# Combining norms: row sum from an addition's accumulator, squares on ScalarE, gain and bias rows two tiles behind

## The diff under test

In a norm that combines, the second addition also gives out its row sum (`accum_out`), and one small multiply makes of it minus the mean; `bn_stats` and `bn_aggr` are left out there. ScalarE passes over the tile with `Square`, with minus the mean as bias, and its accumulated output is the sum of squares; it writes the squares over the weighed expert row, which nobody reads any more. The square root takes 1/1024 as its scale. The gain and bias rows of tile t-2 are now applied in VectorE's loop behind the sums of tile t, and those of the last two tiles behind the loop, ahead of VectorE's evacuations. Every second evacuation of PSUM goes to VectorE in the norm that combines and transposes; before, ScalarE had all eight. Norms without `combine` run as before.

```diff
--- before.py
+++ after.py
@@ -1182,7 +1182,7 @@
         weighted, stats, roots, scales, normed, turned, step, loaded, prepared, out_v, out_a, highs, lows, aside = (
             sem(x) for x in ("weighted", "stats", "roots", "scales", "normed", "turned", "step", "loaded", "prepared",
                              "out_v", "out_a", "highs", "lows", "aside"))
-        summed = sem("summed")
+        summed, centred, squared = (sem(x) for x in ("summed", "centred", "squared"))
         ctx = ExitStack()
         bn = self.sbuf(ctx, "bn", [P, n, 12])
         mv = self.sbuf(ctx, "mv", [P, n, 4])
@@ -1191,7 +1191,7 @@
         if combine:
             Y, weight, YT = combine if len(combine) == 3 else (*combine, self.sbuf(ctx, "y", [P, n, 2, DM]))
         items = [(k, part) for part in range(len(turn["parts"])) for k in range(KD)] if turn else []
-        by_dve = [finish is None and k % 2 == 0 for k, _ in items]
+        by_dve = [(finish is None or combine is not None) and k % 2 == 0 for k, _ in items]
         count = [sum(1 for j in range(i + 1) if by_dve[j] == by_dve[i]) for i in range(len(items))]
 
         def evac(eng, i):
@@ -1231,7 +1231,10 @@
                         order.done(dve.scalar_tensor_tensor(out=src, in0=src, scalar=ALPHA, in1=YT[:, t, 0, :],
                                                             op0=ALU.mult, op1=ALU.add))
                         order.done(dve.scalar_tensor_tensor(out=src, in0=YT[:, t, 1, :], scalar=weight[:, t, 1:2],
-                                                            in1=src, op0=ALU.mult, op1=ALU.add))
+                                                            in1=src, op0=ALU.mult, op1=ALU.add,
+                                                            accum_out=mv[:, t, 2:3]))
+                        dve.tensor_scalar(mv[:, t, 0:1], mv[:, t, 2:3], -1.0 / DM, None, ALU.mult).then_inc(centred, 1)
+                        return
                     for c in range(2):
                         ins_ = dve.bn_stats(bn[:, t, 6 * c:6 * c + 6], src[:, c * BANK:(c + 1) * BANK])
                     order.done(ins_)
@@ -1247,9 +1250,16 @@
                     ins_ = dve.reciprocal(inv[:, t, 0:1], mv[:, t, 3:4])
                     if kind == "ln":
                         order.done(ins_)
-                        ins_ = dve.scalar_tensor_tensor(out=inv[:, t, 1:2], in0=mv[:, t, 0:1], scalar=-1.0,
+                        ins_ = dve.scalar_tensor_tensor(out=inv[:, t, 1:2], in0=mv[:, t, 0:1], scalar=1.0 if combine else -1.0,
                                                         in1=inv[:, t, 0:1], op0=ALU.mult, op1=ALU.mult)
                     ins_.then_inc(scales, 1)
+
+                def finish_rows(t):
+                    if t == 0:
+                        dve.wait_ge(loaded, 16 * len(loads))
+                    dve.wait_ge(turned if turn else normed, t + 1)
+                    order.done(dve.tensor_tensor(tiles[t][1], tiles[t][1], finish[0], ALU.mult))
+                    order.done(dve.tensor_tensor(tiles[t][1], tiles[t][1], finish[1], ALU.add))
 
                 def lower(i):
                     dve.wait_ge(highs, i + 1)
@@ -1262,11 +1272,16 @@
                     statistics(t)
                     if t >= 1:
                         scale(t - 1)
+                    if combine and t >= 2:
+                        finish_rows(t - 2)
                     if t == 1 and turn and "prepare" in turn:
                         dve.wait_ge(loaded, 16 * len(loads))
                         turn["prepare"](dve, order)
                         dve.sem_inc(prepared, 1)
                 scale(n - 1)
+                if combine:
+                    finish_rows(n - 2)
+                    finish_rows(n - 1)
                 for i in range(len(items)):
                     if by_dve[i]:
                         evac(dve, i)
@@ -1275,12 +1290,9 @@
                 if turn and "XS" in turn:
                     lower(len(items) - 2)
                     lower(len(items) - 1)
-                if finish:
-                    dve.wait_ge(loaded, 16 * len(loads))
+                if finish and not combine:
                     for t in range(n):
-                        dve.wait_ge(turned if turn else normed, t + 1)
-                        order.done(dve.tensor_tensor(tiles[t][1], tiles[t][1], finish[0], ALU.mult))
-                        order.done(dve.tensor_tensor(tiles[t][1], tiles[t][1], finish[1], ALU.add))
+                        finish_rows(t)
 
             @block.scalar
             def _(act):
@@ -1306,8 +1318,15 @@
                 for t in range(n):
                     if combine and t + 1 < n:
                         weigh(t + 1)
-                    act.wait_ge(stats, t + 1)
-                    act.activation(mv[:, t, 3:4], mv[:, t, 1:2], ACT.Sqrt, bias=eps_t[:, :]).then_inc(roots, 1)
+                    if combine:
+                        act.wait_ge(centred, t + 1)
+                        act.activation(YT[:, t, 0, :], tiles[t][0], ACT.Square, bias=mv[:, t, 0:1],
+                                       accum_out=mv[:, t, 1:2]).then_inc(squared, 1)
+                        act.wait_ge(squared, t + 1)
+                    else:
+                        act.wait_ge(stats, t + 1)
+                    act.activation(mv[:, t, 3:4], mv[:, t, 1:2], ACT.Sqrt, bias=eps_t[:, :],
+                                   scale=1.0 / DM if combine else 1.0).then_inc(roots, 1)
                     if t >= 1:
                         normalise(t - 1)
                 normalise(n - 1)
```

## The computation

```python
# layer_norm, called on H after each sublayer (reference.py)
def layer_norm(x, g, b):
    xf = x.astype(jnp.float32)
    mu = jnp.mean(xf, -1, keepdims=True)
    var = jnp.mean(jnp.square(xf - mu), -1, keepdims=True)
    return ((xf - mu) * lax.rsqrt(var + LN_EPS) * g + b).astype(x.dtype)
...
    for i in range(DEPTH):
...
        h = layer_norm(alpha * h + y, ln_g[i, 0], ln_b[i, 0])
        y = hier_moe(h, moe_w_group[i], moe_w_expert[i], moe_w_gate[i], moe_w_up[i], moe_w_down[i])
        h = layer_norm(alpha * h + y, ln_g[i, 1], ln_b[i, 1])
```

## Where the time went without the edit

| | before |
|---|---|
| timed, median of 3 | 4187.75 us |
| profiled execution, its own time | 4191.66 us |
| span of the profile | 4189.9 us |
| VectorE busy | 2606.3 us (62%) |
| ScalarE busy | 2211.5 us (53%) |
| TensorE busy (matmul) | 3484.8 us (83%) |
| 841 to 890 us (`m0_ln`): VectorE, ScalarE, TensorE busy | 31.80, 21.09, 7.52 us |
| 1772 to 1807 us (`m1_ln`): VectorE, ScalarE busy | 26.37, 11.48 us |
| one 128x1024 pass in the norms: scaling on ScalarE, addition on VectorE | 1.15 us, 1.22 to 1.28 us |
| one table load of ScalarE | 1.28 us |

### Its profile

The page is one execution under the profiler, slowest core; times in us unless marked ns, Lnnn a source line. Parts: engine busy times, 40 slices in busy tenths (PEclk is TensorE's granted clock), DMA queues, the critical chain, the costliest instruction groups (busy, mean ns, idle before and its releaser), DMA issues. The chain is left out here.

```text
span 4189.9 us, 51108 instructions
## 1 busy us (share of the span) xinstructions
PE 3484.8 (83%) x17534; PEld 2845.6 (68%) x17534; DVE 2606.3 (62%) x3467; ACT 2211.5 (53%) x2784; POOL 579.4 (14%) x264
## 2 busy tenths in 40 slices
PE   6779999837979999756988777999797987859987
PEld 5767777636757777534888555888675777548865
DVE  3659999844559999786455555444344564555545
ACT  2539998733449999665344442333233444534433
POOL 0005433400005334300002110000000010300000
PEclk9879999968979999888999768999998988779998
DMA  3039999821049999784110000111121210012222
GB/s 103 19 133 398 419 419 412 338 80 43 24 152 416 418 416 416 321 331 195 58 49 28 1 28 28 68 70 60 53 63 41 70 63 1 1 57 100 91 82 78
DMA packets 138104, 643.30 MB, mean 154 GB/s; under 512 B 22002, under 2 KB 33620, under 8 KB 74324
## 3 DMA queue, kind: packets, MB, share of 16 engines
q1 hardware_dynamic: 126484, 620.85, 38.5%
q0 software_dynamic: 10080, 16.80, 1.1%
q10 hardware_dynamic: 1392, 3.74, 0.2%
HBM read 636.82 MB, written 24.41 MB: 158 GB/s over the span
## 5 line engine op out<-in xcount | busy, mean ns | idle before, releaser
L1522 DVE TENSOR_TENSOR w_low<-w_raw,w_high 128x2048 fp32r<-128x2048 f32 x392 | 881.9, 2284 | 63.5 <-ACT w_high L1519 62.0
L1519 ACT CAST w_high<-w_raw 128x2048 fp32r<-128x2048 f32 x392 | 747.3, 1913 | 87.3 <-DMA w_raw<-in_moe_down_dram 40.0
L1829 PE MATMUL banks<-w_high,x_split 128*128 128x512 f32 x1024 | 420.5, 411 | 45.7 <-DVE w_low L1522 38.3
L1829 PE MATMUL banks<-w_low,x_split 128*128 128x512 f32 x1024 | 407.0, 397 | 0.0
L534 PE MATMUL banks<-w_high,x_high 128*128 128x512 f32 (+2 forms) x808 | 310.6, 384 | 68.7 <-DVE w_low L455 44.7
L422 ACT CAST w_high<-w_raw 128x512 fp32r<-128x512 f32 (+2 forms) x200 | 118.1, 590 | 446.0 <-PE banks L534 417.4
L2915 PE MATMUL banks<-x_high,w_high 128*128 128x512 f32 (+1 forms) x1056 | 318.6, 355 | 35.3 <-DVE w_low L2955 35.3
L2915 PE MATMUL banks<-x_high,w_low 128*128 128x512 f32 (+1 forms) x1056 | 317.7, 355 | 0.0
L2915 PE MATMUL banks<-x_low,w_high 128*128 128x512 f32 (+1 forms) x1056 | 317.7, 355 | 0.0
L534 PE MATMUL banks<-w_low,x_high 128*128 128x512 f32 (+2 forms) x808 | 303.4, 375 | 0.0
L534 PE MATMUL banks<-w_high,x_low 128*128 128x512 f32 (+2 forms) x808 | 302.8, 375 | 0.0
(11 more groups left out here) (394 smaller groups left out, 7543.0 us busy)
## 6 DMA issues: line engine op xcount, KB each, us to landing
w_raw<-in_moe_gate_dram SPq DMA_DIRECT2D x132, 1024.0 KB, 10.5
w_raw<-in_moe_up_dram SPq DMA_DIRECT2D x132, 1024.0 KB, 10.0
w_raw<-in_moe_down_dram SPq DMA_DIRECT2D x132, 1024.0 KB, 10.9
w_raw<-in_w_ada_dram SPq DMA_DIRECT2D x48, 1024.0 KB, 10.7
w_raw<-in_ffn_w_up_dram SPq DMA_DIRECT2D x44, 1024.0 KB
w_raw<-in_ffn_w_down_dram SPq DMA_DIRECT2D x88, 256.0 KB, 2.7
w_raw<-in_w_cols_dram SPq DMA_DIRECT2D x48, 256.0 KB, 2.7
w_raw<-in_w_out_dram SPq DMA_DIRECT2D x32, 256.0 KB, 3.3
```

The source lines that it names most:

```text
L1519: act.copy(ex["WS"][0][:, v % HIGH, :], ex["WR"][:, v % RAW, :]).then_inc(ex["high"], 1)
L1522: dve.tensor_tensor(ex["WS"][1][:, v % LOW, :], ex["WR"][:, v % RAW, :], ex["WS"][0][:, v % HIGH, :].bitcast(F32), ALU.subtract).then_inc( ...
L1829: ins_ = pe.matmul(GU[b][m], stationary(b, kk), WS[w][:, s, k * BANK:(k + 1) * BANK], start=(kk == 0 and w == 0), stop=(kk == KD - 1 and w ...
```

## Forecast, written ahead of the run

VectorE's chain was taken to bound both combining norms, since it ends each stretch. Savings of 4.1 us (second) and 6.7 us (first) make 10.8, less 0.4 for a table load: 4187.75 - 10.4 = 4177.3 us, range 4173 to 4182.

## On the chip

The edit hardly moved the run time (-0.16%).

| | before | after |
|---|---|---|
| median of 17 timed runs | 4188.99 us | 4182.79 us |
| lowest and highest of them | 4184.70, 4195.64 us | 4176.91, 4192.44 us |
| ratio to before | | 0.9984, 95% interval 0.9977 to 0.9991 |
| span of the profiled execution | 4189.9 us | 4175.1 us |
| first norm, VectorE's memset to its last instruction | 48.22 us | 40.42 us |

The kernel is 6.2 us faster by the medians; the interval of the ratio, times 4189 us, is 3.8 to 9.6 us. The two norms together are 7.80 + 4.36 = 12.2 us shorter in the profile. The two spans differ by 14.8 us, which is more than the norms and more than the medians: one pair of profiled executions can't carry the sum, and a good part of what follows is about that. One later run of the kernel before, of 8089.83 us at a granted clock of 0.40, is left out of the comparisons.

What follows compares the result with a forecast made beforehand.

Steps and rivals of the forecast that it cites:

- forecast 6.7 us: First norm: gain and bias passes two tiles behind fill VectorE's waits, end near 882.8 instead of 889.5, 6.7 us earlier.
- forecast 4.1 us: Second norm: 5.2 us shed, less 0.9 of waiting and 0.2 of semaphores, saves 4.1 us, all at the end.
- 5.2 us of statistics: Each norm: VectorE sheds 1.3 us a tile by replacing the statistics, about 5.2 us.
- 0.9 back for one wait: VectorE waits once, about 0.9 us, for the third tile's weighing, which sits behind the first square and root.
- forecast 0.4 us of loss: Both norms: 0.4 us taken off the 10.8 saved, as the square root's table load may follow the first square openly.
- The feared reload per tile: Both norms: squares and roots reload tables twice per tile, 16 loads of 1.28 us, about 4192 us; slower overall: chance 0.04.
- the milder case: Both norms: only one extra ScalarE table load in each, about 4180 us; no chance of its own given.
- Shared evacuations: First norm's tail: VectorE takes four PSUM evacuations at about 0.6 us, behind the last gain and bias passes.
- a tail of 8.2 us: First norm, after VectorE is free near 874.4: eight low parts at 0.69 and four evacuations at about 0.6, 8.2 us.
- the sum: Whole kernel: 4.1 + 6.7 = 10.8 us, less 0.4, taken off 4187.75 us, gives 4177.3 us.
- the band of within 0.2%: Whole kernel: time within 0.2% of before, chance 0.26, against 0.70 for faster by over 0.2% and 0.04 slower.

## Looking back

### Why the prediction was off in size and right in direction

**The main cause of the measured outcome is that the two combining norms became 12.2 us shorter**, 48.2 to 40.4 and 33.2 to 28.8 us, to within 0.1 us in both profiles of the changed kernel, while the kernel's median fell by 6.2 us. VectorE ends both norms. It needs 1.37 us less per tile (start of the second addition to start of the next tile's first, 2.77 before, 1.40 after), and, in the first norm, it no longer runs the gain and bias passes after everything else. With the two parts put in separately, the moved passes alone saved 6.5 us and the new statistics alone 4.6.

**First norm: forecast 6.7 us, measured 7.8.** The forecast was that the gain and bias passes fill VectorE's waits, that the transposes end 29.4 us behind the norm's start, VectorE is free of these passes 33.1 us behind it and the end is at 41.5. The profile has 29.07, 32.5 and 40.42. The order of the work was as forecast, and each of the three times came a little earlier; the share of the evacuations is another matter, below.

**Second norm: forecast 4.1 us, measured 4.36.** The forecast took 5.2 us of statistics off and gave 0.9 back for one wait, that for the third tile's weighing, and 0.2 for semaphores. The wait came once, with 0.68 us, and one of 0.26 us for the first root stood ahead of it.

**The table load: forecast 0.4 us of loss in the two norms, on top of the waits.** It did move into the open, between the first square and the first root: 1.28 us, and 1.31 us from the end of the accumulator read (850.86) to the root's start (852.17). But its loss is the wait for the weighing: that pass ran from 852.37 to 853.50, and 1.28 us earlier it would, by an estimate from these rows, have ended at 852.2, ahead of 852.85, where VectorE began to wait. So the 0.4 was counted twice. The Trainium skill, "ScalarE: Activation LUTs", section "What ACT_TABLE_LOAD costs", gives 1283 ns for the load and about 2.66 us for the switch with its drain; the first agrees, the whole does not here, where the root starts 0.02 us behind the load. The same section's 280 ns + 0.833 ns per element for a pass with a bias pointer makes 1133 ns for 1024 columns, an estimate by that page, and the squares took 1.13 to 1.15 us.

**The feared reload per tile, from squares and roots that need different tables, did not come.** The line of the root had six table loads in the whole program before and six after, and the squares' line had none. Nor did the milder case, one extra load in each norm.

**Shared evacuations: counted in the forecast as four of VectorE's twelve operations in a tail of 8.2 us.** The tail took 7.9 us, which is in part luck. The forecast's own terms, eight low parts at 0.69 and four evacuations at 0.6, add up to 7.9 and not to 8.2; the evacuations took 3.1 us and not 2.4 (the kernel before shows 0.80 us for one of this size elsewhere), the low parts 5.1 and not 5.5, and they overlap a little. And sharing brought nothing: with ScalarE evacuating all eight, the first norm was 39.57 us and not 40.4, because VectorE's half stands behind its last gain and bias passes and ScalarE waited 3.41 us for the first of them.

**The step that failed is the sum: "4187.75 - 10.4 = 4177.3 us", with a range up to 4182.** It took what the norms save off the median of the kernel before and put any change of the other 4,100 us at nothing, without a reason; three runs had lain within 2 us. The norms saved 1.8 us more than the 10.4, and still the median fell by only 6.2 us, to 4182.79. The other 4,100 us don't repeat: 17 runs of the kernel before spread over 10.9 us and 17 of the changed one over 15.5 us, and stages of identical code differ by up to 7 us between profiles. Nor was 4187.75 the kernel's median; it was 4188.99 over 17 runs, which is 1.2 us of the 5.5 between forecast and measurement. The measured 0.16% lies in the band of within 0.2%, to which the forecast had given a chance of 0.26, against 0.70 for more.

**Is the missing 6 us given back by the change? That stays open.** The profiles don't show where. The saving is not lost at the ends of the norms: from the memset of the first norm to the next stage's first matmul are 52.9 and 52.6 us in the two profiles of the kernel before and 44.8 and 44.7 in the two of the changed one, and in the second norm 45.3 and 44.7 against 40.5 and 40.5. The span without the two norms is 4108.5 and 4105.0 us before and 4105.9 and 4106.7 changed; in the five profiles of kernels with part of the change or with ScalarE's evacuations it is 4108.3 to 4115.5. No stage is longer in all seven profiles with the change or part of it, but one of 163 us, by 0.74 us.

The timed runs say less. Seven kernels were timed beside the kernel before in two later sessions, from an unchanged copy over either norm or either part alone to the change with ScalarE's evacuations. The mean of each is 1.2 to 4.6 us above the mean of the kernel before less what the norms save; but the unchanged copy is so too, by 1.2 us (ratio 1.0006, 0.9996 to 1.0016). A least-squares line through the seven means falls by 1.00 us for each us saved, with a standard error of 0.09, but it mixes the two sessions, in which the kernel before had means of 4189.1 and 4191.2 us. With a level of its own for each session the slope is 0.90, standard error 0.14, and with the runs of the kernel before counted in as well 0.75, standard error 0.09. These fits don't decide between the full saving and a loss of a quarter of it. Two comparisons do exclude the full saving: the first, of 17 runs each, by 2.6 us, and that of 12 later runs of the changed kernel, whose interval ends at 10.5 us where the norms saved 12.3. The runs show no cause for that.

### What to carry to other kernels

Work taken off the engine that ends a stretch shows up only as far as its waits don't grow in turn: the statistics alone freed about 5 us per norm and gave 2.3, and became worth their price only with the gain and bias passes there to fill the waits for ScalarE. Sharing the evacuations with an engine that had other work queued ahead of them made the first norm 0.8 us longer; look at the queue's order and not at who has the lower busy share. And before a change worth 0.3% is judged, see how far a byte-identical copy scatters: here single runs of one kernel spread by 11 to 18 us, the local stretches by 0.1, so the stretch in the trace says more about the change than the time of the kernel.

### What the runs showed of the hardware that was not expected

The first feed-forward loop's matmuls have two paces. In seven of nine profiles the stage took 389.3 to 389.9 us, in two, with the same code, 396.4. Groups by line from 2640 to 3000 us, matmuls of 128x512, in the kernel before once more and in the one with the moved passes alone (x instructions, busy us, mean ns, idle):

```profile
L2915 PE MATMUL banks<-x_high,w_high 128*128 128x512 f32 x342 | 133.7, 391 | 0.0
```

```profile
L2937 PE MATMUL banks<-x_high,w_high 128*128 128x512 f32 x333 | 134.2, 403 | 0.0
```

The granted clock was 1.00 of 2.4 GHz in both stretches, and the surplus grows evenly: 0.29 us with every 88 matmuls, from the first to the last of 2,112. Another pair of stages took 466.2 and 466.3 us in two profiles and 469.0 to 469.5 in the other seven. What sets the pace was not tried. An execution that draws the slow pace is about 6.8 us slower, more than the whole measured effect of the change.
